# A triangular inverse in a DeltaNet encoder block: products of 64x64 weights in place of 32x32, and level operands made one ahead

## The diff under test

The matrices are no longer compact: each row keeps its 64 columns. The operand on the weight side of a product is now a 64x64 block that is zero outside its two 32x32 diagonal blocks (or, in `cross`, holds only off-diagonal ones), and one product serves a whole chunk; the moving operand stays packed in 32 columns. So `chunks` issues 20 and 16 products in place of 40 and 32. Only `cross2` keeps the 32x32 products. For this, VectorE masks whole levels of 1280 columns in one instruction, masks `a_t` by direction after the decays, makes the first inverse in two instructions, and widens each `g_c` by two masked copies (`g_wide`); ScalarE widens each new transposed inverse by two masked copies (`tri_x`) ahead of the packed one. Level 1 is made ahead of the first `grow`; later levels follow the `grow` before theirs. The step `kk` moves behind the `tokens` of the last key head, the key lengths and scan columns move behind the second `grow` and the second level, and `decayed_keys` moves from level 2 to after the last `join`, since its buffer now holds operands. The twelve mask loads and the POOL step that packed masks go.

```diff
@@ -182,7 +182,7 @@
-    s += [("kk", 0), ("kk", 1)]
     upto(("tokens", H - 1))
-    s += [("key_factors",), ("make_k", 0), ("make_k", 1), ("seed",)]
+    s += [("kk", 0), ("kk", 1), ("key_factors",), ("make_k", 0), ("make_k", 1), ("seed",), ("level", 1)]
     fill(START_FILL)
     for l in range(GROW):
         for what in ("grow", "join") if l else ("grow",):
             for g in range(GROUPS):
                 s.append((what, g, l))
                 fill(INVERSE_FILL)
-                if l == 0 and g == 0:
-                    s += [("key_lengths",), ("scan_columns",)]
-            if what == "grow":
+            if what == "grow" and l:
                 s.append(("level", l + 1))
-        if l == 2:
-            s.append(("decayed_keys",))
+            if what == "grow" and l < 2:
+                s += [("scan_columns",)] if l else [("first_inverse",), ("key_lengths",)]
+    s.append(("decayed_keys",))
...
@@ -566,20 +562,9 @@
         def level_masked(eng, l):
 
-            half, m = (slice(0, Q), mask_c[:, :, l, :]) if l < GROW else (slice(Q, C), None)
-            m = m[:, 0:NB] if l < GROW else dir_c[:, :, half]
-            m_back = mask_c[:, NB, l, :] if l < GROW else inc_c[1][:, half]
-            eng.tensor_tensor(n_c[l][:, 0:NB * H].rearrange("p (b h) n -> p b h n", b=NB), a_all[:, :, :, half],
-                              m.unsqueeze(2).broadcast_to([P, NB, H, Q]), ALU.mult)
-            return eng.tensor_tensor(n_c[l][:, NB * H:], a_own[:, :, half],
-                                     m_back.unsqueeze(1).broadcast_to([P, H, Q]), ALU.mult)
+            return eng.tensor_tensor(n_wide[l % 2], a_sets, off[l].unsqueeze(1).broadcast_to([P, SH, C]), ALU.mult)
...
@@ -657,13 +642,6 @@
-            from_dirs = masks_in[:, M_INC64:M_OFF].rearrange("p (i n) -> p i n", n=C)
-            from_off = masks_in[:, M_OFF:M_OFF + GROW * C].rearrange("p (l n) -> p l n", n=C)
-            for t in range(4):
-                rows, h = quarter(t), t % 2
-                for x in range(2):
-                    sp.dma_start(dirs_c[rows, :, quarter(x)], from_dirs[rows, :, quarter(x ^ h)]).then_inc(maskin_s, 16)
-                sp.dma_start(off_c[rows], from_off[rows, :, quarter(h)]).then_inc(maskin_s, 16)
...
@@ -760,10 +738,7 @@
                 for d in range(DIRS):
-                    gates = flat(gate_x[d][:, g])
-                    for t in range(4):
-                        last = mm(bank(g, GH)[quarter(t)].rearrange("p i (x n) -> p i x n", x=2), strict[d][:, quarter(t)],
-                                  own_half_first(gates, t % 2), start=d == 0, stop=d == 1)
+                    last = mm(bank(g, GH), strict[d], flat(gate_x[d][:, g]), start=d == 0, stop=d == 1)
...
 
                 for i in range(GH):
-                    for t in range(4):
-                        keys = k_t[:, i % H:i % H + 1, (g * GB + i // H) * P + t // 2 * C:][:, :, 0:C]
-                        last = mm(bank(g, GH)[quarter(t), i:i + 1].rearrange("p i (x n) -> p i x n", x=2),
-                                  keys[:, 0, quarter(t % 2)], own_half_first(keys, t % 2), start=True, stop=True)
+                    for e in range(2):
+                        keys = k_t[:, i % H, (g * GB + i // H) * P + e * C:][:, 0:C]
+                        last = mm(bank(g, GH)[half(e), i, :], keys, keys, start=True, stop=True)
...
-            def blocks(g, at, lhs, rhs, out_of=0, rhs_of=0):
-
-                for i in range(g * GS, (g + 1) * GS):
-                    for t in range(4) if i < NB * H else (2, 3):
-                        last = mm(compact_bank(at)[quarter(t ^ out_of), i - g * GS, :], lhs(i, quarter(t)),
-                                  rhs(i, quarter(t)), start=True, stop=True)
+            def chunks(g, at, lhs, rhs):
+
+                for i in range(GS):
+                    for e in range(2) if g * GS + i < NB * H else (1,):
+                        last = mm(compact_bank(at)[half(e), i, :], lhs(half(e), i), rhs(half(e), i), start=True, stop=True)
                 return last
...
             def grow(g, l):
                 if l == 0:
                     pe.wait_ge(seed_s, 1)
-                    blocks(g, g, each(n_c[0]), lambda i, rows: ident32[rows, :]).then_inc(gap_s[g], 1)
+                    pe.wait_ge(ident32_s, 1)
+                    chunks(g, g, sets_of(n_wide[0], g), lambda rows, i: ident32[rows, :]).then_inc(gap_s[g], 1)
                     return
                 pe.wait_ge(n_s, l)
                 pe.wait_ge(x_s[g], l)
-                blocks(g, g, each(n_c[l]), each(x_c)).then_inc(gap_s[g], 1)
+                chunks(g, g, sets_of(n_wide[l % 2], g), sets_of(x_c, g)).then_inc(gap_s[g], 1)
 
             def join(g, l):
                 pe.wait_ge(gev_s[g], l)
                 if l == 1:
-                    pe.wait_ge(seed_s, 2)
+                    pe.wait_ge(seed_s, 3)
                     pe.wait_ge(kcopy_s, H)
                 else:
                     pe.wait_ge(xt_s[g], l - 1)
-                blocks(g, g, each(xt_c), each(g_c)).then_inc(join_s[g], 1)
+                chunks(g, g, sets_of(tri_x, g), sets_of(g_c, g)).then_inc(join_s[g], 1)
+                pe.wait_ge(gwide_s[g], l)
                 if g == 1:
                     pe.wait_ge(xt_s[0], l)
                 elif l > 1:
                     pe.wait_ge(xt_s[1], l - 1)
-                blocks(g, 2, each(g_c), each(xt_c)).then_inc(join_s[g], 1)
+                chunks(g, 2, lambda rows, i: g_wide[g][rows, i, :], sets_of(xt_c, g)).then_inc(join_s[g], 1)
 
             def cross(g):
                 pe.wait_ge(n_s, GROW)
                 pe.wait_ge(x_s[g], GROW)
-                blocks(g, g, each(n_c[GROW]), each(x_c), out_of=1).then_inc(gap_s[g], 1)
+                chunks(g, g, sets_of(n_wide[GROW % 2], g), sets_of(x_c, g)).then_inc(gap_s[g], 1)
 
             def cross2(g):
                 pe.wait_ge(gev_s[g], GROW)
                 pe.wait_ge(xt_s[g], GROW - 1)
-                blocks(g, g, each(g_c), each(xt_c), out_of=1).then_inc(gap_s[g], 1)
+                for i in range(g * GS, (g + 1) * GS):
+                    for t in range(4) if i < NB * H else (2, 3):
+                        last = mm(compact_bank(g)[quarter(t ^ 1), i - g * GS, :], g_c[quarter(t), i, :],
+                                  xt_c[quarter(t), i, :], start=True, stop=True)
+                last.then_inc(gap_s[g], 1)
...
@@ -1134,29 +1112,22 @@
             def decay(g):
                 act.wait_ge(dsum_s, g + 1)
                 if g == 0:
-                    A(own_decay[quarter(2)], bank(g, GH)[quarter(2), 0:H, :], ACT.Exp)
-                    A(own_decay[quarter(3), :, 0:Q], bank(g, GH)[quarter(3), 0:H, Q:C], ACT.Exp)
-                    A(own_decay[quarter(3), :, Q:C], bank(g, GH)[quarter(3), 0:H, 0:Q], ACT.Exp).then_inc(owndec_s, 1)
+                    A(own_decay[OWN], bank(g, GH)[OWN, 0:H, :], ACT.Exp).then_inc(owndec_s, 1)
                 A(flat(a_t[:, g]), bank(g, GH), ACT.Exp).then_inc(dexp_s, 1)
 
             def join(g, l):
                 act.wait_ge(join_s[g], 2 * l - 1)
                 A(of_group(x_c, g), compact_bank(g), ACT.Copy).then_inc(x_s[g], 1)
                 act.wait_ge(join_s[g], 2 * l)
+                for h in range(2):
+                    A(of_group(tri_x, g)[:, :, quarter(h)], compact_bank(2), ACT.Copy, scale=in_half[h])
                 A(of_group(xt_c, g), compact_bank(2), ACT.Copy).then_inc(xt_s[g], 1)
-            def cross(g):
-
-                act.wait_ge(xt_s[g], GROW - 1)
-                in_half = [off[GROW][:, (1 - h) * Q:(1 - h) * Q + 1] for h in range(2)]
-                for h in range(2):
-                    A(of_group(tri_x, g)[:, :, quarter(h)], of_group(xt_c, g), ACT.Copy, scale=in_half[h]).then_inc(trih_s[g], 1)
             def decayed_keys():
 
                 act.wait_ge(scol_s, 1)
                 act.wait_ge(kcopy_s, H)
-                act.wait_ge(dsum_s, GROUPS)
+                act.wait_ge(join_s[1], 2 * (GROW - 1))
...
@@ -1451,30 +1422,54 @@
             def kk(g):
                 dve.wait_ge(kk_s[g], 1)
                 dve.wait_ge(dexp_s, g + 1)
+                if g == 0:
+                    link(V.tensor_tensor(a_own, bank(0, H), a_own, ALU.mult))
                 link(V.tensor_tensor(flat(a_t[:, g]), bank(g, GH), flat(a_t[:, g]), ALU.mult))
 
+            def decay(g):
+
+                dve.wait_ge(dexp_s, g + 1)
+                if g == 0:
+                    link(V.tensor_tensor(a_own, a_t[:, 0, 0], inc64[1].unsqueeze(1).broadcast_to([P, H, C]), ALU.mult))
+                link(V.tensor_tensor(a_t[:, g], a_t[:, g], dirs[:, g * GB:(g + 1) * GB].unsqueeze(2)
+                                     .broadcast_to([P, GB, H, C]), ALU.mult))
+
             def make_k(g):
 
                 if g == 0:
-                    link(V.tensor_tensor(a_own, a_t[:, 0, 0], over(minus_c1[:, 0, 0, :], C), ALU.mult))
+                    link(V.tensor_tensor(a_own, a_own, over(minus_c1[:, 0, 0, :], C), ALU.mult))
```

(29 more changed lines are left out.)

54 lines of the change are left out of this document (24 added, 30 removed).

## The computation

```
decay = exp(where(tri, g[..., :, None] - g[..., None, :], -inf))
a = where(strict, einsum('bhncd,bhnjd->bhncj', k * beta, k) * decay, 0)
t_inv = triangular_solve(eye + a, eye)      # 64x64, unit lower triangular, one per chunk, head, direction
u, w = t_inv @ (v * beta), t_inv @ (k * beta * exp(g))
```

## Where the time went without the edit

| | |
|---|---|
| three runs | 369.03, 370.35, 372.56 us; median 370.35 us |
| profiled execution | 374.3 us, span 372.5 us on core 0, the slowest (the cores: 358.1 to 372.5 us) |
| TensorE matmul, weight load | 304.3 us (82%), 187.4 us (50%), 3998 records each |
| VectorE, ScalarE, POOL | 116.0 us (31%), 104.8 us (28%), 21.6 us (6%) |
| DMA | 74.86 MB, mean 201 GB/s |
| chain that ended last | TensorE 62%, VectorE 13%, DMA 11%, issue 8%, ScalarE 4% |

### One profiled run, no edit

One profiled execution on the slowest core, in us unless ns is written; L12 is line 12 of the kernel. 1 busy time (PEld: TensorE's weight loads), 2 busy tenths in 40 slices (PEclk: granted clock), 3 DMA queues, 4 the chain that ended last, 5 costly groups with the idle time before them and its releaser, 6 DMA issues.

```text
span 372.5 us, 8822 instructions; the slowest of 8 cores (358.1 to 372.5 us)
## 1 busy us (share of the span) xinstructions
PE 304.3 (82%) x3998; PEld 187.4 (50%) x3998; DVE 116.0 (31%) x256; ACT 104.8 (28%) x223; POOL 21.6 (6%) x28
## 2 busy tenths in 40 slices
PE   0679999767697656789699989998889999796853
PEld 0669896666696323244265655664334333221243
DVE  1773785675240500121314362222111000000114
ACT  4731489352226100113022211144131111000132
POOL 1540202000000100000004000000000000000000
PEclk9967999986898967859889999998999999989985
DMA  7996330300300699711553339999799999999700
GB/s 181 305 331 156 113 116 0 116 2 2 116 5 4 183 309 326 252 67 50 182 225 116 114 128 355 291 359 288 266 321 326 327 341 338 344 350 386 318 0 28
DMA packets 15572, 74.86 MB, mean 201 GB/s; under 512 B 3632, under 2 KB 6320, under 8 KB 7088
## 3 DMA queue, kind: packets, MB, share of 16 engines
q1 hardware_dynamic: 15536, 74.31, 60.0%
HBM read 74.04 MB, written 0.26 MB: 199 GB/s over the span
## 4 chain that ended last, share of the span: by engine, by line
PE 62%; DVE 13%; DMA 11%; issue 8%; ACT 4%; SPq 0%; DVEq 0%; ACTq 0%
PE dense L995 27%; DMA a_wide<-stream 8%; PE extra L784 7%; PE dense L712 3%; PE dense L714 3%; DMA xn<-x_in 2%; PE dense L713 2%; PE dense L1035 2%; PE extra L853 2%; DVE n_lo L1316 2%; PE extra L886 2%; PE dense L1011 2%; DVE kv_lo L528 2%; PE extra L896 2%; PE extra L826 1%
## 5 line engine op out<-in xcount | busy, mean ns | idle before, releaser
L712 PE MATMUL dense<-n_hi,kv_hi 128*128 128x264 f32 x128 | 43.9, 343 | 15.0 <-DVE kv_lo L528 12.6
L714 PE MATMUL dense<-n_hi,kv_lo 128*128 128x264 f32 x128 | 40.1, 314 | 1.5 <-issue 1.5
L713 PE MATMUL dense<-n_lo,kv_hi 128*128 128x264 f32 x128 | 40.1, 313 | 0.0
L712 PEld LDWEIGHTS dense<-n_hi,kv_hi 128*128 128x128 f32 x128 | 27.6, 216 | 17.9 <-DVE kv_lo L528 13.1
L784 PE MATMUL extra<-ring_c 32*32 32x32 f32 x1296 | 17.9, 206 | 15.9 <-issue 15.9
L714 PEld LDWEIGHTS dense<-n_hi,kv_lo 128*128 128x128 f32 x128 | 27.9, 218 | 1.8 <-issue 1.7
L784 PEld LDWEIGHTS extra<-ring_c 32*32 32x32 f32 x1296 | 16.0, 117 | 23.9 <-issue 23.4
L713 PEld LDWEIGHTS dense<-n_lo,kv_hi 128*128 128x128 f32 x128 | 27.9, 218 | 0.0
L995 PE MATMUL dense<-ring_b,n_own 128*64 128x512 f32 x72 | 27.8, 649 | 0.0
L1217 ACT ACTIVATE conv_t<-dense 128x512 f32<-128x512 f32 x12 | 7.2, 598 | 72.3 <-PE dense L995 63.8
L995 PE MATMUL dense<-ring_b,k_t 128*64 128x512 f32 x88 | 26.0, 596 | 1.0 <-issue 1.0
(11 more groups left out here) (301 smaller groups left out, 464.8 us busy)
## 6 DMA issues: line engine op xcount, KB each, us to landing
ring_b<-stream SPq DMA_DIRECT2D x29, 1024.0 KB, 14.2
ring_a<-stream SPq DMA_DIRECT2D x28, 1024.0 KB, 11.7
ring_c<-stream SPq DMA_DIRECT2D x6, 1024.0 KB, 9.6
a_wide<-stream SPq DMA_DIRECT2D x3, 1024.0 KB, 16.8
xn<-x_in SPq DMA_DIRECT2D x4, 528.0 KB, 9.5
ring_a<-stream SPq DMA_DIRECT2D x2, 512.0 KB, 9.8
masks<-masks_in SPq DMA_DIRECT2D x1, 800.0 KB, 12.7
h_t<-x_own SPq DMA_DIRECT2D x1, 256.0 KB, 12.7
```

The source lines that it names most:

```text
L712: mm(o, kv_hi[:, i % 2, w], n_hi[:, k, t], start=first_k, stop=False)
L713: mm(o, kv_hi[:, i % 2, w], n_lo[:, k, t], start=False, stop=False)
L714: last = mm(o, kv_lo[:, i % 2, w], n_hi[:, k, t], start=False, stop=last_k)
```

## A guess before measuring

The prediction took the inverse's finish to fix the end, with TensorE stalled for instruction blocks. On core 0, -16.6 + 11.2 - 3.6 + 1 - 5 = -13 us from 370.35 gave about 358 us; range 347 to 369.

## Measured

Run time went down by 5.9%.

The changed kernel takes 348.76 us (median of 4 runs, 347.52 to 350.65), the kernel before 370.67 us beside it (369.03 to 372.56): a ratio of 0.941 [0.935, 0.948], 21.9 us less. The forecast was 358, the range 347 to 369.

A forecast was written before the change was run, and what follows sets the result against it.

The forecast's parts named there:

- The cause: Ahead of the block products: TensorE uses up blocks of 256 instructions before the next arrive; 19.1 us of stalls, core 0.
- The fifth rival: Ahead of the block products: the stalls do not come from the count of instructions and stay; 379 us, chance 0.04.
- the first rival: In the products: wider weight loads cost nothing, hidden under the other half's streams; 347 us, chance 0.12.
- Stalls, -16.6: Before `maps`, core 0: fewer instructions, 19 blocks become 11, 4 of 20.6 us stalls stay; bounds -20.6 and -8.
- Products, +11.2: In 14 inverse passes: 28 calls with 64x64 products take 1.22 us each, not 0.82; bounds 0 and +41 us.
- the third: In the products: weight loads run one after the other, 2.3 us a call; 391 us, slower, chance 0.08.
- Level, -3.6: Ahead of the second `grow`: level 1 made earlier removes most of a 4.86 us wait; bounds -4.9 and 0.
- New waits, +1: In the inverse: all new waits, with ScalarE's added copies ahead of the transposed inverse, cost 1 us; bounds 0 and +10.
- The second rival: In the joins: the gain goes into new waits for VectorE and ScalarE, +10 us; 368 us, no change, chance 0.12.
- Clock, -5: Before `maps`: core 0's granted clock rises from 0.80 to core 1's 0.87, saving 5 us; bounds -10 and +10.
- The fourth rival: Before `maps`: the granted clock falls instead, 0.80 to 0.65, +20 us in place of -5; 383 us, chance 0.04.
- A microsecond before `maps` is one at the end: After the first `maps`: the weight-streaming tail stays about 184 us, so time saved before it is saved at the end.

The follow-up runs named there:

- The first experiment: The changed kernel with each 64x64 product again issued as 32x32 products from the same widened operands, everything else as changed: 362.20 us, ratio 0.983 to the kernel before.

## Looking back

### Why the prediction was right, and where its terms were off

- **The cause** was right, and shown: the stalls ahead of the products come with TensorE's instruction count, at multiples of 256. The first experiment brings them back with nothing but the small products; with 6 passes small they are back in part, though not evenly. The fifth rival (379) fell, and with it the rule of the Trainium skill beside it. A slip on the way changes nothing: 0.82 us is a call of 80 records, that is 40 products.
- **The number** was off, and the range held narrowly, in part by luck. Core 0 lost 28.6 us in the stretch where the sum has 13, and all five terms erred to the same side. (370.35 less the sum is 357.35, which the prediction calls about 358.) The measured 348.76 lies near the range's lower end, which the first rival had set by products that cost nothing; they cost 10 us, and what the stalls and the clock gave beyond the sum made up for it.
- **Stalls, -16.6:** all 20.6 us of core 0 went, the lower bound. The step that failed is the 4 us left over. The prediction expected a block to last 9 us in a stretch of 100; it lasted 84.2 / 11 = 7.7 us in the mean, and still nothing waited. The 7.0 to 7.4 us of the earlier trace rows are no fixed price of a block: they were read with the DMA engines full. With a DMA share of 0.02 the kernel before used one in 3.52 us without a wait on core 0, and the changed kernel used one in 5.70 us (each line has 256 instructions or some more, loads counted):

```profile
106.62:110.14 3.52, 3.52 (x128) 3.19 (x129) 2.69 (x5) 1.35 (x2) 0.00 (x0) 1.00 0.02 5
```

```profile
85.60:91.30 5.70, 5.70 (x130) 5.37 (x128) 5.11 (x9) 3.80 (x7) 0.00 (x0) 1.00 0.13 23
```

- **Products, +11.2:** right to 2 us. The call is 1.19 to 1.28 us for the 1.22 taken, but the calls of a join were cheaper before than the 0.82 taken: 1.51 / 2 = 0.76. At full clock 12 single calls gain 0.46 us and 16 calls of joins 0.47 us, 13 us together; +9.25 on core 0 and +10.0 in the mean have the higher clock in them. The way to the number, half clock as the picture of a load twice as wide, held; the first rival (no price, 347) and the third (one after the other) fell, the third's price being real for the order that was tried. The Trainium skill's page "TensorE: Matmul & The Clock Gate", section LDWEIGHTS, by which the prediction worked out 1.07 us a call, gave the load rightly (53 ns, 55 measured); the call is dearer than 20 such loads, and why isn't shown. The group with 16 products costs as much as that with 20; its last four products all lie in one half, and 24 x 31 + 8 x 55 ns = 1.18 us would explain it. That is worked out, not shown.
- **Level, -3.6:** -4.9 in the trace of core 0; in time 3.3 us alone and 3.2 to 5.2 us when undone. Right within the noise.
- **New waits, +1:** +0.5 us on core 0 (the 1.3 us ahead of line 721, less 0.8 of odd pieces before). The fills covered VectorE's and ScalarE's copies. The second rival fell. The runs with one unit show how thin the cover is: waits of 0.5 to 1.4 us for these copies come up there.
- **Clock, -5:** the term that was mis-sized most, and the reason why the kernel gained 22 us and not 13. The other work of TensorE shrank by 12.85 us on core 0, outside the bound of -10, and by 7.6 us in the mean. The prediction raised core 0 only to core 1's 0.87, as if core 1 were undisturbed; it had stalls of 14.1 us itself, and every core rose to 0.94 to 0.98. So "core 1 has no clock to win" failed too: core 1 ended 16.0 us earlier. The fourth rival (383) fell here, but a low clock without stalls did show, at 0.56 to 0.76 over the stretch, once only one unit stood between the steps.
- **A microsecond before `maps` is one at the end:** right. The tail is 183.0 to 186.4 us after, 184.0 to 187.8 before, and 180 to 188 in the runs with the product's shape or the level's order changed, while the stretch went from 83 to 135 us. It does not hold when projection units are moved out of the stretch: then the tail gets them.

### What to carry to other kernels

Where TensorE stands still with "issue" and its operands ready, count its instructions between the ends of the stalls: if multiples of one constant come out, bigger products help though each is dearer, and the price of a product is read by its loads, which overlap only if neighbours lie in different halves of the rows. When stalls go, size the clock from what undisturbed work costs at 1.00, not from the next core, which stalls too. And before thinning out the big matmuls between small ones to shorten a stretch, look at the granted clock: they may be what brings it back.

### What the runs showed of the hardware

- TensorE ran at 1.2 GHz for 99 us while busy, by the profile, for 99.78 of 100.28 us, in a row of products of 64x64 weights with 32 moving columns and one projection unit between the steps; with two units it was back within 11 us of the first product. Waits didn't keep it low, there were 0.5 us of them. Which property of the row does it, these runs don't tell.
- TensorE's instructions came late at multiples of 256 of them, loads counted: in the kernel before 5.7 us of stalls a core before the weight stream set in at about 125 us, and 12.2 us beside it.
- Whether the clock falls, or comes back, differs between cores that run the same instructions: 0.60 and 0.94 over the same 30 us after the same stall, 0.58 and 0.93 over a whole stretch.
- Two loads of 64 columns into different halves of the rows take some 61 ns together, 55 ns each if they follow one another in one half.
